# The down product of a feed-forward layer as seven block products in place of four output quarters

## What was changed

The down product of each layer becomes seven block products over 11 steps each, 77 steps of 24 matmuls. With A the weight and B the activation, both in two by two blocks (inner halves by output halves, inner halves by token halves), the sums are S1 = A21 + A22, S2 = S1 - A11, S3 = A11 - A21, S4 = A12 - S2 and T1 = B12 - B11, T2 = B22 - T1, T3 = B22 - B12, with B21 - T2 for the last; the products run in the order A12 B21, A11 B11, S2 T2, S3 T3, A22 (B21 - T2), S1 T1, S4 B22. Products 3 to 5 go on summing in the banks of the second, and product 7 in those of the sixth. GpSimd makes S2; VectorE makes T2 in eleven groups during steps 12 to 30 (`group_sum`), and S1, S3, S4, T1, T3 and B21 - T2 one step before their use (`step_sum`). Each step splits one weight piece and one activation tile. The banks are folded into x seven times, from the third step after a product's end. The core of the diff:

```diff
@@ -57,6 +57,7 @@
 QC = HALF // 2
 KH = KC // 2
 FH = FC // 2
+DR = 6
 SCALE_A = float(QK) ** -0.5
 SCALE_M = float(DH) ** -0.5
 
...
         hx = ExitStack()
-        gs_low = sb("gs_low", [P, 16, 2, HALF], F32R, hx)
+        gd_raw = sb("gd_raw", [P, DR, 2, HALF], F32, hx)
+        hx.close()
+        hx = ExitStack()
+        gd = sb("gd", [P, DR, 2, HALF], F32R, hx)
+        stage_b = sb("stage_b", [P, 2, HALF], F32, hx)
+        b22 = sb("b22", [P, FH, HALF], F32, hx)
+        t2_a = sb("t2_a", [P, 7, HALF], F32, hx)
...
-        gs_up = sb("gs_up", [P, 8, 2, HALF], F32R, s8)
+        t2_b = sb("t2_b", [P, FH - 7, HALF], F32, s8)
+        sb("s8_gap", [P, 256], F32, s8)
+        a11 = sb("a11", [P, FH, KH * P], F32, s8)
+        stage_w = sb("stage_w", [P, 2, KH * P], F32, s8)
+        s2_a = sb("s2_a", [P, 9, KH * P], F32, s8)
+        sb("s8_wr", [P, 5 * 2 * KH * P], F32, s8)
+        s2_b = sb("s2_b", [P, FH - 9, KH * P], F32, s8)
         s8.close()
...
-        STEPS_D = 4 * FC
+        STEPS_D = 7 * FH
+        ORDER_D = (2, 1, 6, 7, 4, 5, 3)
+        LOADS_D = {2: 3, 1: 1, 6: 0, 7: 2, 4: 2, 5: 0, 3: 1}
+        QUARTER_D = (0, 0, 2, 3, 1, 3, 2)
+        GROUP_AT = [12 + 9 * f // 5 for f in range(FH)]
+
+        def part_of(st):
+
+            return st // FH, ORDER_D[st // FH], st % FH
+
+        def piece_of(st):
+
+            p, i, f = part_of(st)
+            return FH * (2, 7, 4, 3).index(i) + f
 
...
@@ -864,50 +901,72 @@
                         load_half(0)
                         load_half(1)
 
-                def load_d(st):
-
-                    j, h, q, f = part_of(st)
+                def down_weight(dst, f, q, sem):
+                    sp.dma_start(dst, wdn[l, f, :, q * KH * P:(q + 1) * KH * P]).then_inc(sem.sem, 16)
+
+                def activation(dst, f, h, sem):
+
+                    sp.wait_ge(g_out[f % 2].sem, g_out[0].at(l, 16 * (f // 2 + 1)))
+                    sp.dma_start(dst, acts[f][:, h * HALF:(h + 1) * HALF]).then_inc(sem.sem, 16)
+
+                def load_step(st):
+
+                    p, i, f = part_of(st)
+                    sem, ring = d_in[st % 4], gd_raw[:, st % DR, 1, :]
                     if st >= 4:
-                        sp.wait_ge(f_wlo.sem, f_wlo.at(l, d_nth(st - 4)))
-                    else:
-                        sp.wait_ge(f_wlo.sem, f_wlo.at(l, low_nth(FC - 1, 4)))
-                    sp.dma_start(d_raw(st), wdn[l, f, :, q * KH * P:(q + 1) * KH * P]).then_inc(d_in[st % 4].sem, 16)
-
-                def load_g(n):
-
-                    f = n % FC
-                    if n >= 2:
-                        sp.wait_ge(f_wlo.sem, f_wlo.at(l, g_nth(n - 2)))
-                    if n < 24:
-                        i = (1, 6, 5, 2, 7, 3)[n // 4]
-                        sp.wait_ge(f_pr.sem, f_pr.at(l, nth(FC - 1, i)))
-                    else:
-                        sp.wait_ge(f_pr.sem, f_pr.at(l, 7 * FC + n - 1))
-                    sp.wait_ge(g_out[f % 2].sem, g_out[0].at(l, 16 * (f // 2 + 1)))
-                    sp.dma_start(g_slot(n)[:, 1, :].bitcast(F32), acts[f][:, n // FC * HALF:(n // FC + 1) * HALF]).then_inc(g_in[n % 2].sem, 16)
+                        sp.wait_ge(f_wlo.sem, f_wlo.at(l, g_nth(st - 4)))
+                    if i == 2:
+                        if st < 4:
+                            sp.wait_ge(f_wlo.sem, f_wlo.at(l, low_nth(FC - 1, 4)))
+                        down_weight(d_raw(st), FH + f, 0, sem)
+                    if i in (7, 4, 3):
+                        down_weight(d_raw(st), f if i == 7 else FH + f, int(i != 3), sem)
+                    if i in (2, 7, 4):
+                        if st >= DR:
+                            sp.wait_ge(f_pr.sem, f_pr.at(l, 7 * FC + st - DR + 1))
+                        else:
+                            sp.wait_ge(f_pr.sem, f_pr.at(l, nth(FC - 1, 5 if st < 4 else 2)))
+                        activation(ring, f if i == 7 else FH + f, int(i == 7), sem)
+                    if i == 2:
+                        down_weight(a11[:, f], f, 0, sem)
+                    if i == 1:
+                        activation(t2_of(f), f, 0, sem)
+
+                def load_group(f):
+
+                    if f == 0:
+                        sp.wait_ge(f_pr.sem, f_pr.at(l, 7 * FC))
+                    if f >= 2:
+                        sp.wait_ge(f_s.sem, f_s.at(l, summed_nth(f - 2)))
+                        sp.wait_ge(f_g2.sem, f_g2.at(l, w_summed_nth(6, f - 2)))
+                    sem = g_in[f % 2]
+                    activation(b22[:, f], FH + f, 1, sem)
+                    activation(stage_b[:, f % 2], f, 1, sem)
+                    down_weight(s2_of(f), f, 1, sem)
+                    down_weight(stage_w[:, f % 2], FH + f, 1, sem)
 
                 def quarter(ap, j):
                     return ap[:, 4 * (j % 2):4 * (j % 2) + 4, j // 2 * HALF:(j // 2 + 1) * HALF]
 
                 for st in range(STEPS_D):
-                    j = st // FC
-                    load_d(st)
-                    if st < FC:
-                        load_g(st)
-                    elif FC + 2 <= st < 2 * FC + 2:
-                        load_g(st - 2)
+                    load_step(st)
                     if st == 3:
                         store(FC - 1)
-                    if st % FC == 6:
-                        if st == 6:
-                            for i in range(2):
-                                sp.wait_ge(g_out[i].sem, g_out[i].at(l, FC // 2 * 16))
...
@@ -1441,15 +1500,13 @@
 
                 def down(st):
 
-                    j, h, q, f = part_of(st)
-                    n = h * FC + f
-                    pe.wait_ge(f_wlo.sem, f_wlo.at(l, d_nth(st)))
-                    if q == 0:
-                        pe.wait_ge(f_wlo.sem, f_wlo.at(l, g_nth(n)))
+                    p, i, f = part_of(st)
+                    fresh = i in (2, 1, 5)
+                    pe.wait_ge(f_wlo.sem, f_wlo.at(l, g_nth(st)))
                     for o in range(4):
                         if f == 0:
                             if st:
-                                pe.wait_ge(f_res.sem, f_res.at(l, 8 * (j - 1) + 2 * (o + 1)))
+                                pe.wait_ge(f_res.sem, f_res.at(l, 8 * (p - 1) + 2 * (o + 1)))
                             elif o == 0:
                                 pe.wait_ge(f_cp.sem, f_cp.at(l, copied_nth(FC - 2, "sg1")))
                             elif o == 1:
...
@@ -1462,9 +1519,9 @@
                         os_ = slice(o * P, (o + 1) * P)
                         for v, (w, a) in enumerate(((0, 0), (0, 1), (1, 0))):
                             for e in range(2):
-                                mm = MM(ps[:, D_BANK[2 * o + e], 0:QC], wr[:, d_slot(st), w, os_], g_slot(n)[:, a, e * QC:(e + 1) * QC],
-                                        start=(f == 0 and v == 0), stop=(f == FC - 1 and v == 2))
-                        if f == FC - 1 and o < 3:
+                                mm = MM(ps[:, D_BANK[2 * o + e], 0:QC], wr[:, d_slot(st), w, os_], gd[:, st % DR, a, e * QC:(e + 1) * QC],
+                                        start=(fresh and f == 0 and v == 0), stop=(f == FH - 1 and v == 2), skip_group_check=True)
+                        if f == FH - 1 and o < 3:
                             mm.then_inc(f_o.sem, 1)
                     mm.then_inc(f_pr.sem, 1)
 
...
                             act.wait_ge(f_wlo.sem, f_wlo.at(l - 1, d_nth(STEPS_D - 1)))
                         if l:
-                            act.wait_ge(f_res.sem, f_res.at(l - 1, 16 + 2 * (c + 1) if c < 4 else 24 + 2 * (c - 3)))
+                            act.wait_ge(f_res.sem, f_res.at(l - 1, 48 + 2 * min(c + 1, 4)))
                     if c >= 2:
                         act.wait_ge(sq_used.sem, sq_used.at(l, which * KC + c - 1))
...
@@ -1937,16 +1994,36 @@
                 for i in (6, 5, 2):
                     weight_high(1, i)
 
+                def d_source(st):
+
+                    p, i, f = part_of(st)
+                    return a11[:, f] if i in (1, 5) else s2_of(f) if i == 6 else d_raw(st)
+
+                def g_source(st):
+
+                    p, i, f = part_of(st)
+                    return t2_of(f) if i in (1, 6, 5) else b22[:, f] if i == 3 else gd_raw[:, st % DR, 1, :]
+
                 def d_high(st):
 
-                    act.wait_ge(d_in[st % 4].sem, d_in[st % 4].at(l, d_landed(st)))
+                    p, i, f = part_of(st)
+                    if LOADS_D[i]:
+                        act.wait_ge(d_in[st % 4].sem, d_in[st % 4].at(l, d_landed(st)))
+                    if i == 6:
+                        act.wait_ge(f_g2.sem, f_g2.at(l, w_summed_nth(i, f)))
+                    if i in (7, 5, 3):
+                        act.wait_ge(f_s.sem, f_s.at(l, t_summed_nth(st)))
                     act.wait_ge(f_pr.sem, f_pr.at(l, slot_free(7 * (FC - 1) + st)))
-                    A(wr[:, d_slot(st), 0, :], d_raw(st), ACT.Copy).then_inc(f_whi.sem, 1)
-
```

(186 more changed lines are left out.)

## What the kernel has to compute

```python
for l in range(DEPTH):                       # DEPTH = 2, both requests, 1152 tokens together
    ...
    x = x + g1 * mix
    h2 = rmsnorm(x, p['norm2_g']) * (1 + sc2) + sh2
    gu = h2 @ p['ffn_w_gu']                                      # 1024 -> 2 * 2816
    x = x + g2 * ((jax.nn.silu(gu[..., :D_FF]) * gu[..., D_FF:]) @ p['ffn_w_down'])   # 2816 -> 1024
```

## Baseline

| | us |
|---|---|
| median of 3 runs (lowest to highest) | 3360.61 (3359.53 to 3361.63) |
| profiled execution, its time | 3363.22 |
| profiled execution, its span in the trace | 3361.4 |
| TensorE (PE) matmuls busy in the span | 3196.8 (95%) |
| VectorE (DVE) busy | 1944.4 (58%) |
| ScalarE (ACT) busy | 1186.4 (35%) |
| GpSimd (POOL) busy | 580.5 (17%) |
| the down product's matmuls (L1465), on `gs_low` | 359.7 busy, x2688 |
| the down product's matmuls (L1465), on `gs_up` | 206.3 busy, x1536 |
| share of the chain that ended last: L1465 | 16% |

### One profiled run, no edit

How to read it: one execution, slowest core, us unless ns; L and a number is a source line. 1 busy time by engine, 2 the same in 40 slices (tenths; PEclk the granted TensorE clock), 3 DMA queues, 4 the chain that set the end, 5 groups by cost and what they waited for, 6 DMA issues and landing times.

```text
span 3361.4 us, 49688 instructions
## 1 busy us (share of the span) xinstructions
PE 3196.8 (95%) x20482; PEld 2899.5 (86%) x20482; DVE 1944.4 (58%) x3167; ACT 1186.4 (35%) x1941; POOL 580.5 (17%) x406
## 2 busy tenths in 40 slices
PE   5999999999799999999989998999996999999999
PEld 4998766668699999999979986666696999999999
DVE  5794745546878878844256857455417444544432
ACT  3222445553432232333132324455515232223321
POOL 0011232212012222200010103222220222221000
PEclk7997989999899999999999979999998999999999
DMA  6210000015324443465321000000221222224542
GB/s 266 92 38 6 13 5 5 3 40 196 118 84 138 135 132 120 137 202 164 99 106 42 31 1 14 5 5 1 82 80 40 79 79 60 79 79 146 181 143 96
DMA packets 105984, 280.78 MB, mean 84 GB/s; under 512 B 10208, under 2 KB 13728, under 8 KB 101408
## 3 DMA queue, kind: packets, MB, share of 16 engines
q1 hardware_dynamic: 105760, 277.61, 25.0%
HBM read 227.60 MB, written 49.98 MB: 83 GB/s over the span
## 4 chain that ended last, share of the span: by engine, by line
PE 84%; DVE 9%; ACT 4%; issue 1%; DMA 1%; POOL 0%; SPq 0%; DVEq 0%; ACTq 0%
PE ps L1434 29%; PE ps L1465 16%; PE ps L956 12%; PE ps L1347 7%; DVE dots_o L2530 2%; PE ps L1312 2%; PE ps L1181 2%; PE ps L1334 2%; PE ps L1333 2%; PE ps L1335 2%; PE ps L1123 1%; PE ps L1083 1%; PE ps L1135 1%; DVE pmx L2420 1%; PE ps L1194 1%
## 5 line engine op out<-in xcount | busy, mean ns | idle before, releaser
L1434 PE MATMUL ps<-t_low,wr 128*128 128x288 f32 x4224 | 578.7, 298 | 21.6 <-ACT diag L1903 10.6
L1434 PEld LDWEIGHTS ps<-t_low,wr 128*128 128x128 f32 x4224 | 573.1, 191 | 22.8 <-issue 17.6
L1434 PE MATMUL ps<-t_up,wr 128*128 128x288 f32 x3168 | 441.8, 300 | 20.1 <-DVE t_up L2558 10.8
L1434 PEld LDWEIGHTS ps<-t_up,wr 128*128 128x128 f32 x3168 | 434.6, 193 | 24.6 <-issue 17.1
L956 PE MATMUL ps<-a_hi,w_halves 128*128 128x384 f32 x1992 | 412.5, 338 | 12.7 <-DVE a_lo L2075 5.1
L956 PEld LDWEIGHTS ps<-a_hi,w_halves 128*128 128x128 f32 x1992 | 350.3, 189 | 23.1 <-issue 7.5
L1465 PE MATMUL ps<-gs_low,wr 128*128 128x288 f32 x2688 | 359.7, 296 | 0.0
L1465 PEld LDWEIGHTS ps<-gs_low,wr 128*128 128x128 f32 x2688 | 358.8, 189 | 0.0
L2420 DVE TENSOR_REDUCE pmx<-ps 128x1 f32<-128x384 f32 (+1 forms) x400 | 213.8, 542 | 175.0 <-PE ps L1312 171.2
L1347 PE MATMUL ps<-pt,va 128*128 128x512 f32 (+1 forms) x608 | 302.1, 579 | 0.0
L1766 ACT ACTIVATE pt<-ps 128x512 f32<-128x512 f32 (+1 forms) x304 | 175.9, 579 | 254.1 <-PE ps L1335 251.8
(11 more groups left out here) (310 smaller groups left out, 4524.4 us busy)
## 6 DMA issues: line engine op xcount, KB each, us to landing
f_raw<-wdn SPq DMA_DIRECT2D x176, 256.0 KB, 3.2
acts<-z SPq DMA_DIRECT2D x44, 576.0 KB, 7.2
f_raw<-wgu SPq DMA_DIRECT2D x24, 1024.0 KB, 6.1
wada_f<-wada_c SPq DMA_DIRECT2D x96, 256.0 KB, 2.8
z<-wgu SPq DMA_DIRECT2D x20, 1024.0 KB, 6.4
w_raw<-win SPq DMA_DIRECT2D x32, 512.0 KB, 3.8
gs_low<-acts SPq DMA_DIRECT2D x56, 288.0 KB, 3.1
wada_o<-wada_b SPq DMA_DIRECT2D x24, 512.0 KB, 4.2
```

The source lines that it names most:

```text
L1434: mm = MM(ps[:, bank + j, 0:QC], wr[:, w_slot(f, i), w, ks], t[:, a, k, j * QC:(j + 1) * QC], start=(first and k == 0 and n == 0), stop=(k ...
```

## Measured

Change in run time: -1.1%.

| | before | after |
|---|---|---|
| median of 4 runs, us (lowest to highest) | 3361.12 (3359.53 to 3364.37) | 3322.24 (3320.10 to 3326.82) |
| span of the profiled execution, us | 3361.4 | 3320.6 |
| down product of both layers, first to last matmul, us | 281.8 + 283.5 = 565.3 | 265.5 + 262.9 = 528.5 |
| TensorE idle within it, us | 1.5 | 27.0 |
| VectorE busy within it, us | 204.3 | 406.9 |

The ratio is 0.9893, with a 95% interval of 0.9875 to 0.9910: 39 us faster. The down product gives 36.8 us of that in the traces. At the pace of before, 563.8 us of busy TensorE for 4224 matmuls, 133.5 ns each, 528 fewer matmuls are 70.5 us. The 3696 that are left would take 493.3 us and took 528.5: 35.2 us were given back.

What follows compares the result with a forecast made beforehand. TensorE was taken as the bound where the change acts: 70.2 - 9 - 2.2 - 2 = 57 us gained, giving 3304 us; contention of VectorE with GpSimd moved the forecast to 3308 us, range 3292 to 3332.

Steps and rivals of the forecast that it cites:

- The matmuls taken out: Down products of both layers: 528 matmuls removed, 70.2 us of TensorE's own time, all on the path if steps are ready within 3.19 us.
- Waits at the folds after products 4 and 6: VectorE, at 3.4 us a step, reaches these folds 2 to 5 us late; TensorE waits 4 to 5 us a layer, 9 in all.
- GpSimd beside VectorE in products 2 and 3: Contention of VectorE with GpSimd in these products of the down product moves the likeliest time from 3304 to 3308 us.
- The larger first loads: At the start of each layer's down product, larger first loads may cost 1 us a layer.
- Two more squares at the start of the second layer: After the last fold, the second layer starts with two more squares, costing 2.2 us.
- The way to a slower kernel: Without overlap in the last four products, 44 steps of 4.16 us give back 85 us: 3375 us; chance of slower 0.07.

## Looking back

### Why the prediction was right in its range and wrong about the wait

The time was forecast as 3308 us, 3292 to 3332, and measured as 3322.24 us, a ratio of 0.9893 to the kernel before. The main cause of the gain is the one forecast: 528 matmuls of 133.5 ns fewer, 70.5 us, in a stage that TensorE bounds. Only half of it arrived; the down products gave 35.2 us back, where the forecast allowed 17 in all (9 + 2.2 + 2, and 4 for GpSimd). That the time still lies in the range is owed to the range, whose upper end left room for some 42 us, and not to the account: the waits came at other folds than was forecast, from causes that it had priced at 4 and 2 us. TensorE stood still for 24.3 us at the folds (VectorE adding the banks into x) after products 1 and 2 of the two layers, and a granted clock of 0.50 after those waits cost some 7.7 us more. VectorE came late to these folds because GpSimd's sums stretched its operations and because loads landed late: with GpSimd's weight sum left out the down products took 509.9 instead of 528.5 us, and with fewer bytes loaded as well 495.5 us.

- **The matmuls taken out, 70.2 us.** Right: at the pace of before they are worth 70.5 us.
- **Waits at the folds after products 4 and 6, 9 us.** The forecast was that two sums a step make VectorE slower than TensorE in products 4 and 6, so that it reaches their folds late. This step failed: after product 4 TensorE did not wait, after product 6 it waited 0.8 us a layer, 1.6 in all. The pace was right: VectorE's steps took 3.38 us in product 4 and 3.33 in product 6 (3.4 forecast), 2.2 in product 5 and 2.71 in product 7. But eleven such steps and a fold of 4 us would be 41.4 us from fold to fold, and VectorE took 35.6 us up to the fold after product 4 and 37.2 up to that after product 6, against some 35.2 for a product on TensorE. Four of the eleven steps between two folds already make the next product's single sum, in 2.1 us each around product 4 and 2.5 around product 6.
- **GpSimd beside VectorE in products 2 and 3, some 4 us.** This was the mis-sized term: with GpSimd's weight sum left out the down products were 18.6 us shorter. GpSimd's 44 operations made VectorE's busy time in the down products 37.1 us longer (406.9 against 369.8 us), 0.84 us for each on average. The help cost more than the work: with the sum moved to VectorE its 44 operations, 0.684 us each, added 25.0 us (394.8 us), and the down products took 516.7 us. The stretched operations, 36 in number, are such whose two inputs lie in SBUF (1.72 to 1.85 us instead of 0.68 to 0.76); the folds, whose tensors are one in PSUM and one in SBUF, kept 0.51 us beside GpSimd. That agrees with the Trainium skill, "SBUF — State Buffer", section "Who interferes with whom": a VectorE instruction with two SBUF inputs contends with a GpSimd instruction that reads SBUF, because its second input comes through the read interface that the two share, and one with at most one SBUF input does not.
- **The larger first loads, 1 us a layer.** In product 1 TensorE waited 0.88 + 0.20 us in the first layer and not at all in the second; with fewer bytes loaded and no GpSimd sum neither wait was left. Their real cost came later: with the DMA engines at 0.98 of their time from 1440 to 1460 us, VectorE was busy for only 11.50 of these 20 us, then waited 2.64 us for the first group's loads (the blocks for the sums S2 and T2), and the fold after product 1 stood behind all that. With GpSimd's sum gone, either putting the fold before the sums (500.4 us) or loading less (495.5 us, with loads of product 1 and of the groups left out together) removed what was left of that wait. With GpSimd's sum in place, putting the fold before the sums moved the waits and won nothing (532.4 us).
- **The halved clock** was not in the forecast. After the first wait 10 matmuls touched a stretch of 2 us, against 17 at a granted clock of 1.00, so the wait of 8.06 us cost more than its length. Where no wait was over 0.94 us, with GpSimd's sum gone and the fold before the sums, the granted clock stayed at 1.00.
- **Two more squares at the start of the second layer, 2.2 us.** No cost: from the start of the first to the end of the last matmul of those sums it takes 8.4 us before (1705.86 to 1714.30) and after (1688.19 to 1696.62).
- **The way to a slower kernel, steps of 4.16 us in the last four products,** did not come about: their steps took 2.2 to 3.4 us.

### What to carry to other kernels

Before work is handed to GpSimd, price what it does to VectorE: here 44 of its two-input operations took 37.1 us from VectorE, more than the 25.0 us that VectorE needed to make the same sums itself. When TensorE waits for banks to be emptied, look first at what makes the emptying engine late, since moving the emptying forward won nothing (532.4 against 528.5 us) until that engine had time, and then it won some 8 us (9.5 measured, of which some 1.7 have another source). A stage's sum of busy time (VectorE 406.9 of 528.5 us) hides such a place: here the loss lay in two products of seven.

### What the runs showed of the hardware that was not expected

- 36 VectorE operations on two SBUF inputs took 1.72 to 1.85 us beside GpSimd's sums, against 0.68 to 0.76 alone, one for each GpSimd operation beside them; GpSimd's operations took 1.29 to 1.91 us there and 1.27 to 1.28 beside the folds, which kept their length (0.508 against 0.506 us).
- With half of their loads left out, GpSimd's sums ran closer together and VectorE's busy time did not fall (409.9 against 406.9 us); halving these loads won only 8.5 us.
- TensorE's granted clock was 0.50 at the end of its wait of 8.06 us and for some 3 us after it, and about 5 us after the waits of 6.81 and 4.04 us in the second layer (10 or 11 matmuls touch each 2 us until 3099 and until 3140 us, 17 after).
- Matmuls of one shape ran at two paces at a granted clock of 1.00. The profiled execution with GpSimd's sum left out and the fold before the sums (3279.38 us, the median of its kernel is 3296.66) took 2777 us outside the down products, the others 2790 to 2796 us. Most of that, some 12 us, is pace: from 2562 us to its first wait in the second down product, at 3091 us, its matmuls started 130.0 ns apart, against 133.3 in the same work of the others (771 matmuls from 2600 to 2700 us, against 752 with fewer bytes loaded). What sets the pace was not found.
